# Shared roots, earlier row normalisation and separate transpose banks in the projection stage of a hybrid encoder layer

## The diff under test

For the blocks from 4 on, q and k of a block share one Ln and one Exp (a step "roots" behind both projections, on 16 columns in place of 8); for blocks 0 to 3 the roots stay separate, in steps of their own. The factor 1/8 of the queries moves from the root's scale into the gain qkg. Rows are normalised three blocks ahead of their projection. The transposes of q and of k are two steps; k uses bank 1 in place of bank 7, and bank 7 joins the projection banks, of which there are now five. The first blocks run in another order: four blocks of q, then of k, then of v. Blocks 4 to 7 of x have input buffers of their own, in the space of weights that come later. The load of the k weights starts once block 2 of x has landed, blocks 4 to 7 of x are loaded once the first half of the k weights has landed, and the tables of branch B are loaded at block 12.

```diff
-        return 2 + n % 4 if kind == "p" else 6 + n % 2
+        return (2, 3, 4, 5, 7)[n % 5] if kind == "p" else 6 + n % 2
 
     def projections(self):
+        def roots(b, what):
+            self.add("roots", b, what, self.proj_bank(b, "q"), self.proj_bank(b, "k"))
+        def rows(b, ahead):
+            if b + ahead <= 16:
+                self.add("norm", b + ahead)
+        def turned(b):
+            if b <= 16:
+                self.add("xtr", b, b % 2 if b < 6 else 0)
+        for b in range(2):
+            self.add("norm", b)
+        for b in range(2):
+            turned(b)
+        for b in (2, 3):
+            self.add("norm", b)
+        turned(2)
+        turned(3)
         for b in range(4):
-            self.add("norm", b)
-        for b in range(3):
-            self.add("xtr", b, b % 2)
-        for b in range(3):
             self.add("proj", b, "q", self.bank("p"))
-        self.add("xtr", 3, 1)
-        for b in range(3):
+            if b:
+                roots(b - 1, "q")
+            if b > 1:
+                self.add("qtr", b - 2)
+        self.add("norm", 4)
+        roots(3, "q")
+        self.add("norm", 5)
+        for b in range(4):
             self.add("proj", b, "k", self.bank("p"))
-        self.add("norm", 4)
-        self.add("xtr", 4, 0)
-        for b in range(3):
+            if b < 2:
+                turned(b + 4)
+                self.add("qtr", b + 2)
+            if b:
+                roots(b - 1, "k")
+            if b > 1:
+                self.add("ktr", b - 2)
+        self.add("norm", 6)
+        roots(3, "k")
+        for b in range(4):
             self.add("proj", b, "v", self.bank("p"))
-            self.add("qktr", b)
-        for b in range(3, 17):
-            if b + 2 <= 16:
-                self.add("norm", b + 2)
+            if b in (1, 3):
+                self.add("ktr", 2 + b // 2)
+        for b in range(4, 17):
             self.add("proj", b, "q", self.bank("p"))
-            if b > 3:
-                self.add("qktr", b - 1)
             self.add("proj", b, "k", self.bank("p"))
-            if b + 2 <= 16:
-                self.add("xtr", b + 2, b % 2)
+            if b > 4:
+                self.add("qtr", b - 1)
+            rows(b, 3)
+            roots(b, "qk")
+            turned(b + 2)
+            if b > 4:
+                self.add("ktr", b - 1)
             self.add("proj", b, "v", self.bank("p"))
-        self.add("qktr", 16)
+        self.add("qtr", 16)
+        self.add("ktr", 16)
...
+    xin += [WB[:, 8192 + 2048 * i:10240 + 2048 * i].bitcast(F32) for i in range(4)]
...
+    def x_slot(b):
+
+        return xin[b if b < 8 else b % 4]
...
-        def qktr(b):
+        def qtr(b):
             nt = blk_info(b)[1]
             take(6, "qT", b)
             e.wait_ge(*at("qn", b))
@@ -652,10 +696,13 @@
                 ins = e.transpose(out=banks_bf[6][:, h * 128:h * 128 + nt], in_=qnb[b % 3][0:nt, h * 128:(h + 1) * 128],
                                   identity=ident[0:nt, 0:nt])
             ins.then_inc(up("qk_tr", "q_tr", b), 1)
-            take(7, "kT", b)
+
+        def ktr(b):
+            nt = blk_info(b)[1]
+            take(1, "kT", b)
...
-                e.wait_ge(*at("ss8", n - 2))
-            e.activation(out=sq[n % 2][0:nt, :], in_=banks[bk][0:nt, :], func=AF.Square).then_inc(up("sq", "sq", n), 1)
-            e.wait_ge(*at("ss8", n))
-
-            eps, mean = (epscol[0:nt, 1:2], 1.0) if what == "q" else (epscol[0:nt, 0:1], 1.0 / 64)
-            e.activation(out=rs8[0:nt, n % 4, :], in_=ss8[0:nt, n % 4, :], func=AF.Ln, bias=eps, scale=mean
-                         ).then_inc(up("rs8", "rs8_ln", n), 1)
-            e.wait_ge(*at("rs8_ln", n))
-            e.activation(out=rs8[0:nt, n % 4, :], in_=rs8[0:nt, n % 4, :], func=AF.Exp, scale=-0.5
-                         ).then_inc(up("rs8", "rs8", n), 1)
-
-        def qktr(b):
+                e.wait_ge(*at("ss8", *sq_order[n - 2]))
+            e.activation(out=sq[n % 2][0:nt, :], in_=banks[bk][0:nt, :], func=AF.Square).then_inc(up("sq", "sq", b, what), 1)
+
+        def roots(b, what, bq, bkk):
+            nt = blk_info(b)[1]
+            own = root_cols[what]
+            e.wait_ge(*at("ss8", b, what[-1]))
+            e.activation(out=rs8[0:nt, b % 2, own], in_=ss8[0:nt, b % 2, own], func=AF.Ln, bias=epscol[0:nt, 0:1],
+                         scale=1.0 / 64).then_inc(up("rs8", "rs8_ln", b, what), 1)
+            e.wait_ge(*at("rs8_ln", b, what))
+            e.activation(out=rs8[0:nt, b % 2, own], in_=rs8[0:nt, b % 2, own], func=AF.Exp, scale=-0.5
+                         ).then_inc(up("rs8", "rs8", b, what), 1)
...
-            e.wait_ge(*at("sq", n))
-            e.tensor_reduce(out=ss8[0:nt, n % 4, :], in_=sq[n % 2][0:nt, :].rearrange("p (g d) -> p g d", g=8), axis=AX.X,
-                            op=ALU.add).then_inc(up("ss8", "ss8", n), 1)
-            e.wait_ge(*at("rs8", n))
-            scale = rs8[0:nt, n % 4, :].unsqueeze(2).to_broadcast([nt, 8, 64])
-            src = banks[bk][0:nt, :].rearrange("p (g d) -> p g d", g=8)
-            if what == "q":
-                if b >= 3:
-                    e.wait_ge(*at("q_tr", b - 3))
-                e.tensor_tensor(out=qnb[b % 3][0:nt, :].rearrange("p (g d) -> p g d", g=8), in0=src, in1=scale, op=ALU.mult
-                                ).then_inc(up("qn", "qn", b), 1)
-            else:
-                if b:
-                    e.wait_ge(*at("kob", b - 1))
-                e.tensor_tensor(out=knf[0:nt, :].rearrange("p (g d) -> p g d", g=8), in0=src, in1=scale, op=ALU.mult
-                                ).then_inc(up("knf", "knf", b), 1)
-
-        def qktr(b):
+            e.wait_ge(*at("sq", b, what))
+            e.tensor_reduce(out=ss8[0:nt, b % 2, root_cols[what]], in_=sq[n % 2][0:nt, :].rearrange("p (g d) -> p g d", g=8),
+                            axis=AX.X, op=ALU.add).then_inc(up("ss8", "ss8", b, what), 1)
+
+        def roots(b, what, bq, bkk):
+            nt = blk_info(b)[1]
+            e.wait_ge(*at("rs8", b, what))
+            for one in what:
+                scale = rs8[0:nt, b % 2, root_cols[one]].unsqueeze(2).to_broadcast([nt, 8, 64])
+                src = banks[bq if one == "q" else bkk][0:nt, :].rearrange("p (g d) -> p g d", g=8)
+                if one == "q":
+                    if b >= 3:
+                        e.wait_ge(*at("q_tr", b - 3))
+                    e.tensor_tensor(out=qnb[b % 3][0:nt, :].rearrange("p (g d) -> p g d", g=8), in0=src, in1=scale,
+                                    op=ALU.mult).then_inc(up("qn", "qn", b), 1)
+                else:
+                    if b:
+                        e.wait_ge(*at("kob", b - 1))
+                    e.tensor_tensor(out=knf[0:nt, :].rearrange("p (g d) -> p g d", g=8), in0=src, in1=scale, op=ALU.mult
+                                    ).then_inc(up("knf", "knf", b), 1)
...
+            if what == "k":
+                e.wait_ge(*at("xin", 2))
...
+                    if what == "rv":
+                        e.wait_ge(*at("xnb", 7))
...
+        e.wait_ge(*at("w", "k", 0))
+        for b in range(4, 8):
+            load_x(b)
+
+        def load_tables():
+            tables = [(Dtab[:].rearrange("p h c -> p (h c)"), c_D), (zeta, c_zeta), (epsx, c_epsx)]
+            for i, (dst, src) in enumerate(tables):
+                key = ("tables",) if i == len(tables) - 1 else ("table", i)
+                e.dma_start(out=dst, in_=src).then_inc(up("tables", *key, by=16), 16)
+            e.dma_start(out=r32[:], in_=st.rearrange("h d e -> d h e")).then_inc(up("r_in", "r_in", by=16), 16)
 
         def norm(b):
-            if b + 4 <= 16:
+            if 4 <= b <= 12:
                 e.wait_ge(*at("xnb", b))
                 load_x(b + 4)
+            if b == 12:
+                load_tables()
```

More of the change, by code:

```diff
@@ L182, in projections, with proj_bank @@
-        self.add("qktr", 16)
+            if b > 4:
[5 more added lines that the diff above has]
+                self.add("ktr", b - 1)
+            self.add("proj", b, "v", self.bank("p"))
+        self.add("qtr", 16)
+        self.add("ktr", 16)
+    def proj_bank(self, b, what):
+        for s in self.steps:
+            if s[0:3] == ("proj", b, what):
+                return s[3]
     PE_US = {"za": 1.95, "rk": 1.95, "rv": 1.95, "rz": 1.95, "rq": 0.98, "ro": 0.5, "ct": 0.5}
@@ L561, in _write_program @@
     rsx = ar.take(18, F32)
-    ss8 = ar.take(32, F32).rearrange("p (n g) -> p n g", n=4)
-    rs8 = ar.take(32, F32).rearrange("p (n g) -> p n g", n=4)
+    ss8 = ar.take(32, F32).rearrange("p (n g) -> p n g", n=2)
+    rs8 = ar.take(32, F32).rearrange("p (n g) -> p n g", n=2)
+    def x_slot(b):
+        return xin[b if b < 8 else b % 4]
     ar, ar2 = Area(WA[:, 0:8192]), Area(TMP)
@@ L654, in qktr @@
             ins.then_inc(up("qk_tr", "q_tr", b), 1)
-            take(7, "kT", b)
+        def ktr(b):
+            nt = blk_info(b)[1]
+            take(1, "kT", b)
```

(50 more changed lines are left out.)

1 line of the change is left out of this document (removed).

## The program it belongs to

```python
def layer_inputs(x, norm_g, w_in, b_gate, qn_g, kn_g):
    h = rmsnorm(x, norm_g) @ w_in                      # x: rows x 1024, w_in: 1024 x 6144
    qa, ka, va, za, qb, kb, vb, zb, ga, gb = jnp.split(h, _split_points(), axis=-1)
    qa = rmsnorm(qa.reshape(B, T, 4, 2, 64), qn_g)     # 8 groups of 64 columns per row
    ka = rmsnorm(ka.reshape(B, T, 4, 2, 64), kn_g)
    va = va.reshape(B, T, 4, 128)
    ...
# then branch A (differential attention on qa, ka, va), branch B (retention on qb, kb, vb),
# the gates, two output projections, the merge, w_out and the residual
```

## Where the time went without the edit

| | us |
|---|---|
| median of 3 runs (lowest, highest) | 873.54 (871.86, 875.80) |
| the profiled execution's own time | 872.65 |
| its span on the slowest core | 870.9 |
| first projection matmul starts | 26.76 |
| TensorE idle, from and to | 39.58, 47.48 |
| first matmul behind the projection stage (L622) | 166.06 |

### Profiler output for the unedited kernel

The page is one execution under the profiler, slowest core; times in us unless marked ns, Lnnn a source line. Parts: engine busy times, 40 slices in busy tenths (PEclk is TensorE's granted clock), DMA queues, the critical chain, the costliest instruction groups (busy, mean ns, idle before and its releaser), DMA issues.

```text
span 870.9 us, 17380 instructions; the slowest of 8 cores (865.2 to 870.9 us)
## 1 busy us (share of the span) xinstructions
PE 724.2 (83%) x5366; PEld 400.5 (46%) x5366; DVE 353.0 (41%) x984; ACT 394.0 (45%) x762; POOL 273.8 (31%) x779
## 2 busy tenths in 40 slices
PE   0678888889888787898887868878799999999996
PEld 0234444345454444555454435444344444566643
DVE  2446666314344343544454354344422223322232
ACT  2345565466565556566465645644332220233300
POOL 1125444504262523425161134322622220122200
PEclk9989999999999999899799998989999999999999
DMA  8836886364040404404040030000593007400047
GB/s 185 208 105 139 215 184 147 96 75 59 5 50 1 50 3 49 49 2 50 1 50 1 2 56 1 2 1 1 117 166 70 0 1 242 134 1 2 1 121 254
DMA packets 42121, 63.03 MB, mean 72 GB/s; under 512 B 20144, under 2 KB 26416, under 8 KB 40624
## 3 DMA queue, kind: packets, MB, share of 16 engines
q0 software_dynamic: 24432, 25.33, 21.2%
q1 hardware_dynamic: 17600, 36.60, 13.1%
HBM read 69.29 MB, written 17.83 MB: 100 GB/s over the span
## 4 chain that ended last, share of the span: by engine, by line
PE 46%; issue 15%; DVE 11%; POOL 11%; ACT 9%; DMA 5%; POOLq 1%; DVEq 1%; SPq 0%; ACTq 0%
PE psall L622 10%; PE psall L867 7%; PE psall L852 6%; PE psall L846 6%; PE psall L878 4%; PE psall L717 4%; DMA KVQ<-x_p 3%; DVE OAB L1106 2%; PE psall L676 2%; DMA OAB<-x_p 2%; POOL smalls L1451 2%; POOL smalls L1445 2%; POOL smalls L1443 2%; POOL smalls L1447 2%; ACT TMP L909 2%
## 5 line engine op out<-in xcount | busy, mean ns | idle before, releaser
L965 ACT ACTIVATE TMP<-psall,btab 128x768 bf16<-128x768 f32 (+2 forms) x204 | 163.9, 829 | 93.8 <-PE psall L676 53.8
L622 PE MATMUL psall<-WB,XNT 128*128 128x512 bf16 (+1 forms) x408 | 103.8, 400 | 13.0 <-DVE TMP L1183 7.2
L717 PE MATMUL psall<-KVQ,TMP 128*128 128x129 bf16 x1088 | 98.4, 225 | 17.7 <-ACT TMP L965 16.6
L643 PE MATMUL psall<-WA,XNT 128*128 128x512 bf16 (+1 forms) x408 | 97.3, 391 | 0.0
L1341 DVE SCALAR_TENSOR_TENSOR TMP<-TMP,psall 128x512 f32<-128x512 f32 (+2 forms) x80 | 47.2, 594 | 118.5 <-PE psall L867 67.8
L717 PEld LDWEIGHTS psall<-KVQ,TMP 128*128 128x128 bf16 x1088 | 71.3, 99 | 47.3 <-issue 38.5
L1535 POOL TENSOR_TENSOR KVQ<-TMP 128x512 bf16<-128x512 f32 (+2 forms) x40 | 43.1, 1078 | 153.1 <-DVE TMP L1341 153.1
L1035 ACT ACTIVATE TMP<-psall,smalls 128x512 f32<-128x512 f32 (+2 forms) x40 | 24.5, 614 | 112.6 <-PE psall L846 112.6
L676 PE MATMUL psall<-KVQ 64*128 64x384 bf16 (+2 forms) x408 | 67.0, 325 | 0.0
L622 PEld LDWEIGHTS psall<-WB,XNT 128*128 128x128 bf16 (+1 forms) x408 | 38.5, 102 | 58.3 <-issue 24.8
L878 PE MATMUL psall<-WA,KVQ 128*128 128x512 bf16 (+1 forms) x272 | 60.8, 386 | 2.5 <-POOL KVQ L1535 2.5
(11 more groups left out here) (150 smaller groups left out, 1173.9 us busy)
## 6 DMA issues: line engine op xcount, KB each, us to landing
OAB<-x_p SPq DMA_DIRECT2D x16, 512.0 KB, 8.2
KVQ<-x_p SPq DMA_DIRECT2D x16, 512.0 KB, 5.3
WB<-w_in POOLq DMA_DIRECT2D x7, 1024.0 KB, 13.6
y_p<-KVQ SPq DMA_DIRECT2D x24, 256.0 KB, 3.4
k_p<-TMP SPq DMA_DIRECT2D x16, 256.0 KB, 2.6
v_p<-TMP SPq DMA_DIRECT2D x16, 256.0 KB, 3.2
WA<-ck POOLq DMA_DIRECT2D x8, 512.0 KB, 7.9
WA<-cv POOLq DMA_DIRECT2D x32, 128.0 KB, 7.7
```

The source lines that it names most:

```text
L622: ins = e.matmul(banks[bk][0:nt, :], lhsT=XNT[:, kc_, c0:c0 + nt], rhs=Wt[:, kc_, :], start=(kc_ == 0), stop=(kc_ == 7))
L643: ins = e.matmul(banks[bk][0:nt, :], lhsT=XNT[:, c, c0:c0 + nt], rhs=Wt[:, c, :], start=(c == 0), stop=(c == 7))
L717: ins = e.matmul(banks[4 + c][:, qi * 129:(qi + 1) * 129], lhsT=p[:, c * 384 + qi * 128:c * 384 + (qi + 1) * 128], rhs=V[:, j - 1, h, 0:12 ...
L965: ins = e.activation(out=p[:, 0:768].rearrange("p (c n) -> p c n", c=2)[:, :, c0:nq], in_=two[:, :, c0:nq], func=AF.Exp, bias=btab[:, col: ...
```

## Measured

The kernel now needs 1.4% less time.

| | us |
|---|---|
| median before, in the same comparison | 873.44 |
| median of the changed kernel (lowest, highest of 4 runs) | 861.95 (857.38, 864.18) |
| ratio, with its 95% interval | 0.986 (0.981 to 0.9909) |
| the profiled execution's own time, its span on the slowest core | 864.18, 862.6 |
| first matmul behind the projection stage, over the 8 cores, before | 164.9 to 167.4, mean 166.0 |

The changed kernel is 1.4% faster.

A forecast was written before the change was run, and what follows sets the result against it. The prediction took the projection stage to be bound by a serial chain of waits between VectorE and ScalarE, with TensorE next. Terms of 12, 7 and 2 us gave 21, counted as 20: 873.5 - 20 = 853.5 us, range 845 to 863.

The forecast's parts named there:

- TensorE sets the pace at 6.67 us: Projection stage, blocks 5 to 16: with waits mostly gone, TensorE's 6.67 us replaces 7.64 us a block, 12 us saved.
- the DMA engines at 92%: Projection stage, 80 to 120 us: DMA is 92% busy at 7.64 us a block, so a faster pace can saturate it.
- the other side's argument: Projection stage: DMA saturates, ScalarE stands before late x blocks, nothing is gained, about 878 us; chance of slower 0.03.
- the start returns about 7 us: Start, TensorE idle 39.6 to 47.5 us: loading x before the k weights, with eight buffers, returns about 7 us.
- the end of the stage returns about 2 us: End of the projection stage: k's transpose no longer waits for two Ln/Exp rounds, about 2 us.
- the stages behind only start earlier, and may lose a little clock: Behind the projection stage: only an earlier start; a fuller TensorE may lose clock, so 20 of 21 us were counted.

## Review

### Why the prediction was right in kind, and half right in size

**The outcome and its cause.** The kernel went from 873.4 to 862.0 us (ratio 0.986). The cause is that the serial loop between VectorE and ScalarE was opened, so that TensorE sets the pace of a block in the projection stage: 7.8 us a block before, 6.1 us where nothing disturbs the changed kernel. With both edits to the loop taken back for blocks 4 to 16 (q and k have a Ln and Exp each again, and rows are normalised two blocks ahead, in front of q), and all else as changed, a block took 8.0 us and the ratio was 0.9998 (0.9988 to 1.0007). So without these two edits to the loop nothing of the gain is left. The opposite was not tried, the two edits alone on the kernel before: whether they need the fifth projection bank and k's own transpose bank is open.

**Which part of the loop.** With only the separate roots of q and k put back, a block took 6.2 to 6.3 us and the stage ended 1.0 us later. With only the row normalisation put back to two blocks ahead, in front of q, a block took 7.0 us and the stage ended 4.8 us later. From block 4 to block 16 the kernel took 92.1 us with both put back, 86.6 with the shared root alone, 80.6 with the earlier rows alone, and 80.7 with both. The place of the row normalisation is the main part: alone it gives all that was kept. Either one helps alone; once TensorE is full and the stores are late, the second adds nothing.

**Step: TensorE sets the pace at 6.67 us, about 1.0 us less a block, 12 us in all.** The mechanism was right, the floor was too high. Its 5.19 us for the matmuls are a time from the chain of waits, but the 0.70 and 0.78 us for the transposes are busy times, and the busy times that the profile gives for neighbouring groups overlap: a group of four transposes shows 0.39 us busy, and the next group starts 0.22 us after its start. From start to start a block takes 6.07 us. The Trainium skill, TensorE: Matmul & The Clock Gate, section "Wait — 56ns, not 53.3ns?", gives start-to-start times at full clock of 215.7 ns for 512 columns and 55.6 ns for 128; an estimate from these for 24 and 16 matmuls is 6.07 us, and the trace agrees with its 6.07 us. So the twelve blocks, 91.7 us before, could have taken 12 x 6.07 = 72.8 us, which is 18.9 us less. The cores kept 11.0 us of it in the mean (91.7 to 80.7 us), and core 0 only 5.0. That 11.0 lies near the 12 forecast is luck: the floor was put too high, and the late stores of the next step, which were in no term, took about as much away.

**Step: the DMA engines at 92% were left as the other side's argument.** This is where the rest of the loop's gain went: a full resource was given a chance, but no term of the sum. It was also sought in the wrong place, at x blocks that land late. What landed late were the value stores. ScalarE copies the values into one of two buffers, whose store must have landed. In the stretch from 80 to 130 us two of these stores took 11.8 and 14.9 us on core 0, and ScalarE stood up to 10.0 us before one copy; then TensorE stood and ran at the lower clock for a time. Over the whole stage ScalarE waited 16 to 25 us for value stores, by core, and not at all before the change. With four buffers in place of two, and the tables of branch B loaded later, these waits were gone and the stage ended 9.0 us earlier in the mean (857.2 us, ratio 0.9806). With four weight loads cut to one eighth and two buffers, all cores ended the stage at 142.8 to 144.8 us in place of 147.8 to 158.3. Between 80 and 130 us a value store landed in 4.3 to 5.8 us before, in 7.9 to 12.3 changed, and in 3.3 to 4.4 with the loads cut (medians of the eight cores). So the weight loads delay the stores. The Trainium skill, DMA: Bandwidth & Descriptors, section "Issuing engines are not separate DMA queues", says that transfers issued from different engines run on the same 16 DMA engines and interleave. The runs agree: the weights are issued by GpSimd and the stores by SyncE, and cutting the first sped up the second.

The landing time is not the whole of it. SyncE issues stores and x loads in one fixed order, and of the 21.3 us from the end of core 0's value copy at 104.5 us to the landing of its store, 6.5 passed before the store was issued. The change itself had moved the tables of branch B, 0.5 MB, in front of this store, and on every core the first key store issued behind them took 2.1 to 5.3 us to issue. With the weight loads cut the tables stood in the same place and the stall was gone, so they are at most a part; what they cost alone was not tried.

**Why the slowest core gained less than the mean.** The delay is not the same on all cores: five ended the stage 15 to 19 us earlier than before, one 11 us, cores 0 and 2 only 8. The metric is the slowest core, so in the profiled execution it gained 8.3 us where the mean core gained 12.3. Before, ScalarE waited for no value store on any core, and the cores ended the stage within 2.5 us of each other. Which core is late is not fixed: in the four executions of the changed kernel the longest spans were those of core 0, of cores 3 and 6, of core 0 and of core 3, and the profiled one was the slowest of the four.

**Step: the start returns about 7 us.** It returned 3.1 us in the mean, by the scaling of k of block 4 (72.3 us before, 69.2 changed). Four blocks of values come in a burst there, and ScalarE waited 6.7 us on core 0 for the store of the first. With four value buffers the start returned 5.1 us (67.2), so about half of what was missing is this wait.

**Step: the end of the stage returns about 2 us.** It returned nothing behind the loop: from the last scaling of k to the first matmul behind the stage it is 2.0 us before and changed. The last block's own step fell from 6.2 to 5.6 us, and that is counted in the 11.0 us above.

**Step: the stages behind only start earlier, and may lose a little clock.** They took 1.7 us more in the mean, and 1 us had been taken off for the clock. Over all the kernels here this part tended to be longer where its granted clock was lower: 709.4 us at 0.95 and 708.6 at 0.94 on two cores, 697.9 at 0.97 on another. Why it took longer after an earlier start was not tried and is open.

Together in the mean core: 3.1 + 11.0 - 1.7 = 12.4 us (12.3 unrounded), where 7 + 12 + 2 - 1 = 20 were forecast. Most of what is missing lies at the start (3.9 us), at the end (2) and behind the stage (1.7), and only 1.0 in the loop, by the luck told above. The slowest core's median gained 11.5 us. The range of 845 to 863 us held the median of 862.0 by 1 us, and two of the four executions, 863.5 and 864.2 us, lay outside it.

### What to carry to other kernels

When a change speeds up a stage whose DMA engines are already near full, put the transfers into the sum as a term: list every ring of two buffers that waits for a store, and ask what the store's landing time becomes at the new pace. Look also at what the engine that issues a store has to issue before it. Moving the same bytes to a quieter stretch moves the stall if a ring turns over quickly there; a deeper ring took the waits for that ring away here, and on three cores the next ring of two then waited. To find TensorE's floor, take start-to-start times from the timeline, not the sum of busy times.

### What the runs showed of the hardware that was not expected

- The delay by DMA differs strongly between cores that run the same program: in one execution the waits for value stores over the stage were 16 us on core 1 and 25 us on core 2.
- The busy times that the profile gives for neighbouring groups on TensorE overlap: PE was busy 20.00 of 20 us with 6.07 us a block, where the groups' busy times add up to 5.34 + 0.39 + 0.61 + 0.39 = 6.73 us.
- GpSimd's copy of the values (128x512, float to bfloat16) took a median of 1604 ns before (612 to 1665, L1427, core 2) and of 610 ns changed (600 to 616, L1492, core 0), with the same shape. In both it was off the path. What it ran beside was not tried.
- Issuing a DMA can itself take long: behind the four table loads the key store's issue on SyncE took 2.1 to 5.3 us on the eight cores, where most issues took 0.3 to 0.5 us. With the weight loads cut to one eighth and the tables in the same place, no single issue between 80 and 130 us took more than 1.6 us on any core.
